# First expert's weights asked for behind the issue of the first block's row transfer

### Which function is being tuned?

```python
def _moe(h, w_router, b_router, w1, w3, w2):
    scores = jax.nn.sigmoid(jnp.einsum('bld,de->ble', h, w_router).astype(jnp.float32))
    grouped = (scores + b_router).reshape(B, L, N_EXPERT_GROUPS, EXPERTS_PER_GROUP)
    sel_group = jnp.argmax(jnp.sum(lax.top_k(grouped, TOP_K)[0], axis=-1), axis=-1)
    ...
    _, top_e = lax.top_k(masked, TOP_K)
    ...
    a = jnp.einsum('bld,edf->blef', h, w1)
    g = jnp.einsum('bld,edf->blef', h, w3)
    hid = jax.nn.silu(a) * g * gates[..., None]
    return jnp.einsum('blef,efd->bld', hid, w2)
```

### What was edited?

GpSimd raises a new semaphore, `lead_asked`, behind the issue of the first block's gather. SyncE waits for it, after it has read the first expert's number, before it asks for that expert's weights.

```diff
@@ -313,6 +313,7 @@
         lead_ready, lead_slots, lead_index, lead_in = (sem(f"lead_{n}") for n in ("ready", "slots", "index", "in"))
+        lead_asked = sem("lead_asked")
@@ -443,6 +444,8 @@
                 sp.wait_ge(lead_ready, L + 1)
                 stop_here(sp, "sp")
                 lead = sp.value_load(from_block[0:1, 1:2], min_val=1, max_val=LEAD * E - 1) // LEAD + L * E
+                sp.wait_ge(lead_asked, L + 1)
+                stop_here(sp, "sp")
                 load_up(lead, 0)
                 load_down(lead, 0)
                 sp.wait_ge(who_ready, L + 1)
@@ -1866,6 +1869,7 @@
                 pool.indirect_dma_start(lead_rows, None, h2_d[:, :],
                                         bass.IndirectOffsetOnAxis(gidx[:, 0:1], 0),
                                         bounds_check=T - 1, oob_is_err=False).then_inc(lead_in, 16)
+                pool.sem_inc(lead_asked, 1)
```

### What did one profiled run look like?

One profiled execution on the slowest core, in us unless ns is written; L12 is line 12 of the kernel. 1 busy time (PEld: TensorE's weight loads), 2 busy tenths in 40 slices (PEclk: granted clock), 3 DMA queues, 4 the chain that ended last, 5 costly groups with the idle time before them and its releaser, 6 DMA issues.

```text
span 919.2 us, 13497 instructions
## 1 busy us (share of the span) xinstructions
PE 736.9 (80%) x4042; PEld 469.1 (51%) x4043; DVE 328.0 (36%) x793; ACT 215.7 (23%) x508; POOL 114.9 (13%) x166
## 2 busy tenths in 40 slices
PE   4799999878994699999329999988799249999810
PEld 1685555545882454545128655555488225445400
DVE  0202202655588310101183131235648851000137
ACT  0320111654010122323124101145600112222310
POOL 0420100001001111113233000000101111011030
PEclk9699999999997699999759999999999669999955
DMA  9983397397157999697384523229520489942141
GB/s 373 407 291 115 131 399 286 150 392 301 76 197 272 373 420 336 219 424 284 108 352 163 183 92 109 94 107 377 221 92 23 165 359 424 419 183 99 47 160 68
DMA packets 38163, 213.48 MB, mean 232 GB/s; under 512 B 7088, under 2 KB 7744, under 8 KB 21200
## 3 DMA queue, kind: packets, MB, share of 16 engines
q1 hardware_dynamic: 19152, 157.39, 43.4%
q0 software_dynamic: 12480, 41.03, 12.5%
q10 hardware_dynamic: 6464, 14.23, 4.3%
HBM read 194.73 MB, written 27.33 MB: 242 GB/s over the span
## 4 chain that ended last, share of the span: by engine, by line
PE 67%; DVE 14%; issue 7%; DMA 6%; POOL 2%; ACT 2%; ACTq 1%; SPq 0%; DVEq 0%; POOLq 0%
PE psum L564 20%; PE psum L731 8%; PE psum L561 7%; PE psum L651 6%; PE psum L740 6%; PE psum L757 4%; PE psum L515 3%; PE psum L768 3%; PE psum L710 3%; DMA big<-in_weights 2%; PE psum L499 2%; DMA v_sb<-h_rows,gcol 1%; POOL shared L1922 1%; DVE stats L1253 1%; PE psum L583 1%
## 5 line engine op out<-in xcount | busy, mean ns | idle before, releaser
L564 PE MATMUL psum<-big 128*128 128x384 f32 x576 | 186.8, 486 | 0.0
L564 PEld LDWEIGHTS psum<-big 128*128 128x128 f32 x576 | 109.3, 190 | 74.7
L1738 DVE SCALAR_TENSOR_TENSOR shared<-shared,psum 128x256 f32<-128x256 f32 x28 | 11.8, 422 | 229.5 <-ACT shared L1174 229.5
L651 PE MATMUL psum<-big 128*128 128x256 f32 x384 | 83.8, 380 | 1.6 <-ACT big L1098 1.6
L651 PEld LDWEIGHTS psum<-big 128*128 128x128 f32 x384 | 72.7, 190 | 11.6 <-issue 2.0
L740 PE MATMUL psum<-big,shared 128*64 128x256 f32 x576 | 74.4, 416 | 3.4 <-ACT shared L1163 2.2
L731 PE MATMUL psum<-big,shared 128*128 128x512 f32 x160 | 72.3, 606 | 0.6 <-issue 0.2
L561 PE MATMUL psum<-big 128*128 128x256 f32 x288 | 67.2, 396 | 1.2 <-ACT big L981 1.2
L561 PEld LDWEIGHTS psum<-big 128*128 128x128 f32 x288 | 57.1, 200 | 10.1 <-ACT big L981 2.0
L740 PEld LDWEIGHTS psum<-big,shared 128*64 128x64 f32 x576 | 45.5, 151 | 28.1 <-issue 10.8
L499 PE MATMUL psum<-const,big 128*128 128x128 f32 x104 | 20.0, 316 | 40.8 <-ACT big L974 28.8
(11 more groups left out here) (291 smaller groups left out, 873.5 us busy)
## 6 DMA issues: line engine op xcount, KB each, us to landing
big<-in_weights SPq DMA_DIRECT2D x80, 1024.0 KB, 7.2
big<-in_experts SPq DMA_DIRECT2D x22, 2048.0 KB, 14.1
big<-in_experts SPq DMA_DIRECT2D x22, 1024.0 KB, 10.9
moe_rows<-ln_b POOLq DMA_DIRECT2D x3, 3584.0 KB, 26.6
moe_rows<-shared ACTq DMA_DIRECT2D x10, 512.0 KB, 3.2
moe_rows<-shared ACTq DMA_DIRECT2D x36, 128.0 KB, 7.0
ln_b<-in_ln POOLq DMA_DIRECT2D x4, 1024.0 KB, 7.0
gate_b<-mod_rows POOLq DMA_DIRECT2D x4, 1024.0 KB, 7.6
```

Of the source, the lines that this page charges most:

```text
L564: ins = pe.matmul(bank(name)[:, 0:T], w[piece][:, k, part * P:(part + 1) * P], hT[:, k, :], start=(k == 0), stop=(k == KC - 1))
L651: ins = pe.matmul(out, mix[:, k, t * P:(t + 1) * P], w[:, k, :], start=(k == 0), stop=(k == KC - 1), skip_group_check=True)
```

### What were the times without the change?

| | |
|---|---|
| median of 3 runs | 916.81 us (912.61 to 917.04) |
| profiled execution, its own time | 920.87 us |
| its span | 919.2 us |
| busy, share of the span | TensorE 80%, VectorE 36%, ScalarE 23%, GpSimd 13% |
| mean granted clock of TensorE, share of full speed | 0.912 |
| chain that ended last | TensorE 67%, VectorE 14%, issue 7%, DMA 6% |

### Did it help?

About level: a run takes 0.43% more time than it did.

The change made the kernel slower: 923.28 us against 918.85 us (medians of 20 runs each, taken side by side), ratio 1.0043 with a 95% interval of 1.0026 to 1.0059. That is 4 us, between 2.4 and 5.4. The ratio leaves out three slow runs (1607.75 and 1370.78 us before, 938.37 after), which the medians still count.

What follows compares the result with a forecast made beforehand. The prediction took the chain through vector index work and the second block's transfer as the bound: 0 gained by the first block, 0 to 2 us lost in the second, about +1 us, giving 917.8 us, range 913.0 to 922.0.

Steps and rivals of the forecast that it cites:

- The first rows meet fewer weights and land near 297 instead of 299.8: First layer, first block's row transfer: with weights requested behind it, rows land near 297 us; up product 2 us sooner at best.
- The weights are asked for 2.9 us later: First layer, SyncE's request for the first expert's 3 MB moves behind GpSimd's 1.12 us issue, from 290.31 to about 293.2 us.
- None of this is on the path; the chain runs through the second block's gather: Both layers: the end is set through vector work on indices and the second block's transfer, 8.87 and 9.50 us, issue unmoved.
- the term of 0 us for the first block: Sum over two layers: the first block's earlier rows gain 0 us, being off the path that sets the end.
- The second transfer takes 0 to 1 us longer: Second block's row transfer overlaps the last of the first expert's weights: 0 to 1 us more, 0 to 2 over two layers.
- The fear that it would be stretched by 3 us: Second block's transfer, starting amid a full weight stream, stretched 3 us in each layer: kernel takes 923 us; chance of slower 0.18.
- SyncE gains almost nothing from early rows: SyncE waits 8.2 us for the table of experts, rows hold it 0.2 more: second expert's weights requested at most 0.2 us earlier.

### Why was the prediction wrong?

The prediction was 917.8 us, about no change, with at most 922.0. Measured were 923.28 us, 0.43% (0.26 to 0.59) above the kernel before. Of the 5.5 us between the two, 2.0 lie in the base: the forecast started from the median of 3 runs, 916.81 us, and 20 runs gave 918.85. The rest is the loss that the forecast did not have.

**Main cause.** The gather of the first block's rows shares the DMA engines with the first expert's weights, and taking its turn there, packet for packet, costs it most of its time. Alone it lands in 2.6 to 3.3 us; beside the weights it took 8.1 and 8.6 us before the change and 9.0 and 9.4 after it. Asking for the weights 2 us later did not get the gather out of their way; it moved the gather's packets from beside weight packets of 8.2 KB on average to beside packets of 11.3 KB (first layer). And these rows lie on the path: the first block's up product waits for them, TensorE's queue reads the table of experts 3.0 us behind the start of that product, and turns the second block 4.7 to 5.0 us behind that read. From the gather's issue to the second block's transposition it took 19.3 and 19.2 us with weights asked for first (means of two traces in the two layers) and 20.15 and 20.2 us with the change, about 1.9 us in both layers together. With the order undone and the new semaphore kept, the time was that of before (ratio 1.000, 0.998 to 1.002). With the weights still late, but the up weights cut into packets of 4 KB, the gather landed in 4.7 us, the same stretch took 19.1 and 19.0 us, and no loss was seen (ratio 1.0005, 0.998 to 1.003).

**"The first rows meet fewer weights and land near 297 instead of 299.8."** This step failed, and with the wrong sign: the rows were turned 9.14 us behind their gather's issue instead of 8.25. A gather is not in the engines when its instruction has been issued: with the engines to itself it had no packet through in its first 1.6 us. In the kernel before, no packet of the gather issued at 291.72 went through before 296. In the trace of the change, the weights asked for at 291.62 had moved 8 packets by 292.7, 1.7 us behind the gather's issue. By 296 they had moved 76, and the gather issued at 291.03 had moved 14.

**"The weights are asked for 2.9 us later."** Mis-sized: 2.0 us. GpSimd's semaphore was raised before the 1.12 us of its instruction were over; SyncE's request came 0.59 us behind the gather's start.

**"None of this is on the path; the chain runs through the second block's gather."** This step failed, and with it the term of 0 us for the first block, which measured 0.9 and 0.7 us of loss. The chain named that gather's 8.87 us, but behind its landing came 1.13 us of "issue" before the transposition that needed it, where a true wait for a gather ended 0.04 us after the landing. TensorE's queue was late: the second block's transposition stood behind its reads of the table of experts, and the first of these began 3.0 us behind the start of the first block's up product, in both layers before and after. The first block could not be late without cost: some 1.7 us of needless work for TensorE on it, in each layer of the kernel before, cost 0 us in one layer of its trace, where the up product then ran at full granted clock, and 1.3 in the other, and 1.7 us in all (ratio 1.0019). A path with that little slack cannot be left out of the sum.

**"The second transfer takes 0 to 1 us longer."** In the trace of the change it took 9.01 us in the first layer (8.87 before), which holds, but 3.4 us in the second (9.50 before), to no use, since the first block was last. The fear that it would be stretched by 3 us did not come true; holding the weights until the first rows had landed did stretch it to 10.6 and 11.4 us.

**"SyncE gains almost nothing from early rows."** Nothing was gained, but not for the reason given: the rows were later and held the second expert's weights for 1.1 us instead of 0.2, so that these were asked for 0.9 us later behind the first gather's issue.

**The size of the loss.** The path accounts for 1.9 us. The first comparison found 4 us (2.4 to 5.4), a second one of the same two kernels 1.6 us (-0.5 to 3.9 by the interval of the ratio); the two intervals overlap. In the profiled execution of the change, the stages that account for the rest (2.3 us in the first layer's expert stage, 4.2 in the second layer's attention) hold the same work at a granted clock of 0.95 instead of 0.98 and 1.00. The runs of the change had a mean granted clock of 0.910 in the first comparison; in the second it was 0.9122, with 0.9119 for the kernel before beside it. So what goes beyond 1.9 us goes with the clock in these traces and runs. Whether the change itself brings the lower clock is open: 12 needless transpositions, meant to lift the clock by keeping TensorE busy during the wait, did not shorten the up product (6.16 and 5.73 us, against 5.90 and 6.01 with the change alone), and cost some 4 us more (ratio 1.0057 against 1.0018).

### What carries over to other kernels?

A gather of small packets that shares the DMA engines with a bulk load pays for the length of the bulk load's packets. Here it was sped up by cutting those packets or by holding the load until the gather had landed, and not by asking for the load 2 us later. What is won there may be taken from the next gather. And where the chain names a transfer but "issue" stands between its landing and its user, look at what the engine's own queue does there, reads of registers and branches included: another path ends there, and it is that path that has no slack, while the transfer has about as much as that "issue".

### What did the runs show of the hardware that was not expected?

The first block's gather moved 0.01 MB in 144 packets, of which 142 were under 512 bytes, and took 3 us alone, 4.7 us beside weight packets of 4 KB, and 8 to 9 us beside packets of 8 and 16 KB: under contention the length of the packets beside it counts for more than its own bytes. In the second layer it moved 0.07 MB in as many packets and took 0 to 0.7 us longer. That the number of its packets sets its time is likely but was not tested. The same up product of 32 matmuls took 3.67 us at a granted clock of 1.00 (2.4 GHz) and 5.49 us at 0.66, and TensorE's queue read its registers behind it 1.7 and 3.0 us after its start, ahead of its end. And 12 needless transpositions just ahead of the first rows made the kernel slower (ratio 1.0057 against 1.0018 for the change beside it) at a lower mean clock, although they lay in a wait.
